# Expert steps of a product-key expert layer: loops and index copies against a written-out stream over rings of six rows

### What is the reference?

```python
def peer(h, wq, keys, u_tab, v_tab):
    q = (xt @ wq).reshape(T, PEER_HEADS, 2, PEER_DK // 2)
    s = jnp.einsum('thpd,hpkd->thpk', q, keys)
    s_top, i_top = lax.top_k(s, PEER_TOPK)
    ...
    best, pos = lax.top_k(cand, PEER_TOPK)
    experts = jnp.take_along_axis(cidx, pos, axis=-1)
    gate = jax.nn.softmax(best, axis=-1)
    def one_chunk(args):
        xch, ech, gch = args
        act = jax.nn.gelu(jnp.einsum('chkd,cd->chk', u_tab[ech], xch))
        return jnp.einsum('chk,chkd->cd', gch * act, v_tab[ech])
```

### Which lines change?

POOL no longer copies indices: each gather reads its column of `expert` directly. Gathers of u and v alternate, u four rows ahead of v (`AHEAD`), over rings of six slots each (`NB`); `diag` keeps four (`NW`). The small gelu operations are done for two experts at a time (`PAIR`), in four DVE operations in another order of factors. All steps are written out with constant wait values; no `Fori` is left in the expert part. PE opens and closes `acc` with the flags of the first and last row's product, and the products by zeros go, as does the buffer `zeros`; ACT waits for the last `v_used` in place of the closing product. To make room, `best` moves into `scratch`, and the descriptor scratch of the software DMA queue is set to 4096 bytes a partition (it had the default of 16384).

```diff
-UR = VR = STEP
-IXB = 4
+PAIR = 2
+NB = 6
+AHEAD = 4
+NW = 4
+SCRATCH = 4096
...
+        def row_in(sems, n):
+            return sems[n % NB].sem, 16 * (n // NB + 1)
...
-                if n % 2:
-                    f["expert_steps"](l, s, t, at + n, 1)
-                    n += 1
-                if n < STEPS:
-                    with eng.Fori((at + n) // 2, (at + STEPS) // 2) as i:
-                        f["expert_steps"](l, s, t, i, 2)
+                for i in range(at + n, at + STEPS):
+                    f["expert_steps"](l, s, t, i, 1)
...
 # PE
-                for a in range(2):
-                    mm(acc[a][:, :], zeros[:, :], h2tok[:, t, 0:512], start=True, stop=False, skip_group_check=True)
...
+                for e in range(i * STEP, (i + 1) * STEP):
+                    row = vrow[:, e % NB, :]
+                    pe.wait_ge(*row_in(v_in, e))
+                    pe.wait_ge(diag_ready.sem, e + 1)
+                    first, last = e % NE == 0, e % NE == NE - 1
+                    mm(acc[0][:, :], diag[:, e % NW, :], row[:, 0:512], start=first, stop=last)
+                    mm(acc[1][:, :], diag[:, e % NW, :], row[:, 512:D], start=first, stop=last).then_inc(v_used.sem, 1)
...
 # ACT
+                for p in range(i * STEP // PAIR, (i + 1) * STEP // PAIR):
+                    act.wait_ge(poly_ready.sem, p + 1)
+                    ac(th[:, p % 2, :], poly[:, p % 2, :], ACT.Tanh, scale=GELU_S * GELU_C).then_inc(th_ready.sem, 1)
+                    act.wait_ge(w_ready.sem, p + 1)
+                    for j in range(PAIR):
+                        e = p * PAIR + j
+                        if e >= NW:
+                            act.wait_ge(v_used.sem, e - NW + 1)
+                        ac(diag[:, e % NW, :], ident[:, :], ACT.Copy, scale=wexp[:, p % 2, j:j + 1]).then_inc(diag_ready.sem, 1)
...
 # DVE, a pair p
+                        dve.wait_ge(*row_in(u_in, e))
+                        v.tensor_tensor_reduce(row, row, h2tok[:, t, :], 1.0, 0.0,
                                                ALU.mult, ALU.add, x[:, j:j + 1]).then_inc(u_used.sem, 1)
+                    dve.wait_ge(u_used.sem, (p + 1) * PAIR)
                     v.tensor_tensor(pol, x, x, ALU.mult).then_inc(gelu_step.sem, 1)
+                    dve.wait_ge(gelu_step.sem, 2 * p + 1)
+                    v.scalar_tensor_tensor(pol, pol, 1.0 / GELU_C, x, ALU.add, ALU.mult).then_inc(poly_ready.sem, 1)
+                    at = p * PAIR - q * NE
+                    v.tensor_tensor(g, x, gate[:, s, t, at:at + PAIR], ALU.mult).then_inc(gelu_step.sem, 1)
+                    dve.wait_ge(gelu_step.sem, 2 * p + 2)
+                    dve.wait_ge(th_ready.sem, p + 1)
+                    if p >= 2:
+                        dve.wait_ge(diag_ready.sem, (p - 1) * PAIR)
+                    v.scalar_tensor_tensor(w, th[:, p % 2, :], 1.0, g, ALU.add, ALU.mult).then_inc(w_ready.sem, 1)
...
 # POOL
+                pool.wait_ge(*v_ready.at("expert", l, s, t))
+
+                def u_row(k):
+                    e = q * NE + k
+                    if e >= NB:
+                        pool.wait_ge(u_used.sem, e - NB + 1)
+                    pool.indirect_dma_start(urow[:, e % NB, :], None, dram["u"],
+                                            bass.IndirectOffsetOnAxis(ap=expert[:, s, t, k:k + 1], axis=0)).then_inc(u_in[e % NB].sem, 16)
+
+                def v_row(k):
+                    e = q * NE + k
+                    if e >= NB:
+                        pool.wait_ge(v_used.sem, e - NB + 1)
+                    pool.indirect_dma_start(vrow[:, e % NB, :], None, dram["v"],
+                                            bass.IndirectOffsetOnAxis(ap=expert[:, s, t, k:k + 1], axis=0)).then_inc(v_in[e % NB].sem, 16)
+
+                for k in range(NE + AHEAD):
+                    if k < NE:
+                        u_row(k)
+                    if k >= AHEAD:
+                        v_row(k - AHEAD)
...
-        nc = bacc.Bacc("TRN2", target_bir_lowering=False, num_devices=1)
+        nc = bacc.Bacc("TRN2", target_bir_lowering=False, num_devices=1, dynamic_dma_scratch_size=SCRATCH)
```

More of the change, by code:

```diff
@@ L170, in build @@
         expert = sb("expert", [P, 2, TT, NE], U32)
[L171 to L178, removed]
+        urow = sb("urow", [P, NB, D])
+        vrow = sb("vrow", [P, NB, D])
+        dots = sb("dots", [P, 2, PAIR])
+        poly = sb("poly", [P, 2, PAIR])
+        th = sb("th", [P, 2, PAIR])
+        gx = sb("gx", [P, 2, PAIR])
+        wexp = sb("wexp", [P, 2, PAIR])
+        diag = sb("diag", [P, NW, P])
         iota16 = sb("iota16", [P, TOPK])
@@ L205, in build @@
         work = scratch[:, 4608:4608 + P]
+        best = scratch[:, 4736:4992].rearrange("p (t h k) -> p t h k", t=TT, h=HEADS)
         pq = scratch[:, 2560:3584].rearrange("p (a b n) -> p a b n", a=2, b=2)
@@ L230, in build @@
         p_ready = signal("p_ready")
-        u_in = [signal(f"u_in{i}", 16) for i in range(UR)]
-        v_in = [signal(f"v_in{i}", 16) for i in range(VR)]
-        ix_ready = signal("ix_ready")
+        u_in = [signal(f"u_in{i}", 16) for i in range(NB)]
+        v_in = [signal(f"v_in{i}", 16) for i in range(NB)]
         u_used = signal("u_used")
-        row_free = signal("row_free")
         poly_ready = signal("poly_ready")
@@ L388, in _ @@
             used = [0]
-            pe.sem_inc(v_used.sem, V_0)
             def take(*key):
@@ L864, in expert_steps @@
             def expert_steps(l, s, t, i, n):
-                for g in range(n):
-                    b = g if n == 2 else i % 2
-                    act.wait_ge(poly_ready.sem, i * n + (g + 1))
-                    ac(th[:, b, :], poly[:, b, :], ACT.Tanh, scale=GELU_S).then_inc(th_ready.sem, 1)
-                    act.wait_ge(w_ready.sem, i * n + (g + 1))
-                    for j in range(STEP):
-                        act.wait_ge(v_used.sem, i * n * STEP + (STEP * (g - 1) + j + 1 + V_0))
-                        ac(diag[:, j, :], ident[:, :], ACT.Copy, scale=wexp[:, b, j:j + 1]).then_inc(diag_ready.sem, 1)
+                for p in range(i * STEP // PAIR, (i + 1) * STEP // PAIR):
[7 more added lines that the diff above has]
+                        ac(diag[:, e % NW, :], ident[:, :], ACT.Copy, scale=wexp[:, p % 2, j:j + 1]).then_inc(diag_ready.sem, 1)
             def expert_end(l, s, t):
-                act.wait_ge(*full.at("acc", l, s, t))
+                act.wait_ge(v_used.sem, (peer_tiles.index((l, s, t)) + 1) * NE)
                 for a in range(2):
@@ L911, in _ @@
             done(v.memset(ones[:, :], 1.0))
-            done(v.memset(zeros[:, :], 0.0))
             done(v.memset(upad[:, :, :], 0.0))
@@ L1236, in expert_steps @@
                 q = peer_tiles.index((l, s, t))
-                for g in range(n):
-                    b = g if n == 2 else i % 2
-                    x, pol, w = dots[:, b, :], poly[:, b, :], wexp[:, b, :]
-                    for j in range(STEP):
-                        dve.wait_ge(u_in[j].sem, i * 16 * n + (16 * g + 16))
-                        v.tensor_tensor_reduce(urow[:, j, :], urow[:, j, :], h2tok[:, t, :], 1.0, 0.0,
+                for p in range(i * STEP // PAIR, (i + 1) * STEP // PAIR):
+                    x, pol, w, g = dots[:, p % 2, :], poly[:, p % 2, :], wexp[:, p % 2, :], gx[:, p % 2, :]
+                    for j in range(PAIR):
+                        e = p * PAIR + j
+                        row = urow[:, e % NB, :]
+                        dve.wait_ge(*row_in(u_in, e))
+                        v.tensor_tensor_reduce(row, row, h2tok[:, t, :], 1.0, 0.0,
```

57 lines of the change are left out of this document (1 added, 56 removed).

### Where does the old version spend its time?

One profiled execution on the slowest core, in us unless ns is written; L12 is line 12 of the kernel. 1 busy time (PEld: TensorE's weight loads), 2 busy tenths in 40 slices (PEclk: granted clock), 3 DMA queues, 4 the chain that ended last, 5 costly groups with the idle time before them and its releaser, 6 DMA issues.

```text
span 3928.9 us, 31801 instructions
## 1 busy us (share of the span) xinstructions
PE 2789.3 (71%) x8036; PEld 1497.8 (38%) x8036; DVE 1954.1 (50%) x4964; ACT 588.1 (15%) x1510; POOL 1749.9 (45%) x1732
## 2 busy tenths in 40 slices
PE   7786745967877886478787677678756266667677
PEld 2464633623333454233353232255446022222222
DVE  0234496475456647823545444425437744444443
ACT  0122001112222110011111111112200011111111
POOL 0000005666566643245566677710000377767775
PEclk9785867988888998799898888886588688888888
DMA  8120216988878875399789899931011499989998
GB/s 294 70 97 0 87 53 224 384 303 294 291 267 304 294 280 207 130 380 374 274 320 331 299 332 350 332 128 54 1 54 54 143 333 336 339 292 337 336 337 292
DMA packets 244558, 943.55 MB, mean 240 GB/s; under 512 B 27451, under 2 KB 31198, under 8 KB 228704
## 3 DMA queue, kind: packets, MB, share of 16 engines
q0 software_dynamic: 221184, 805.40, 57.3%
q1 hardware_dynamic: 23264, 136.80, 9.5%
HBM read 941.05 MB, written 1.05 MB: 240 GB/s over the span
## 4 chain that ended last, share of the span: by engine, by line
PE 38%; DVE 18%; DMA 16%; issue 15%; POOL 10%; ACT 1%; POOLq 1%; SPq 0%; DVEq 0%; ACTq 0%
DMA vrow<-in_v_dram,ix 15%; PE acc L672 9%; PE acc L673 8%; POOL vrow L1312 5%; POOL urow L1303 4%; PE bank L490 4%; PE bank L424 3%; DVE urow L1243 2%; PE bank L526 2%; PE bank L612 2%; PE obank L545 2%; PE bank L634 2%; DVE scratch L1171 1%; PE bank L534 1%; PE bank L493 1%
## 5 line engine op out<-in xcount | busy, mean ns | idle before, releaser
L672 PE MATMUL acc<-vrow,diag 128*128 128x512 f32 x1536 | 953.5, 707 | 614.7 <-DMA vrow<-in_v_dram,ix 604.8
L1243 DVE CUSTOM_DVE_ANT_0 urow<-urow,h2tok 128x1024 f32<-128x1024 f32 x768 | 925.7, 1225 | 714.6 <-DMA urow<-in_u_dram,ix 705.0
L1303 POOL DMA_INDIRECT urow<-in_u_dram,ix x768 | 817.1, 1064 | 682.5 <-DVE dots L1243 363.8
L1312 POOL DMA_INDIRECT vrow<-in_v_dram,ix x768 | 849.3, 1106 | 334.2 <-issue 213.2
L673 PE MATMUL acc<-vrow,diag 128*128 128x512 f32 x1536 | 894.0, 667 | 0.0
L672 PEld LDWEIGHTS acc<-vrow,diag 128*128 128x128 f32 x1536 | 320.6, 222 | 1076.4 <-issue 762.9
L1296 POOL COPY ix<-expert 128x4 uint32 (+1 forms) x192 | 83.5, 435 | 1145.9 <-DVE expert L1213 1145.2
L673 PEld LDWEIGHTS acc<-vrow,diag 128*128 128x128 f32 x1536 | 336.8, 219 | 456.0 <-issue 456.0
L876 ACT ACTIVATE diag<-ident,wexp 128x128 f32<-128x128 f32 x768 | 296.3, 399 | 1014.3 <-PE acc L673 987.1
L634 PE MATMUL bank<-hT,w_sb 128*128 128x256 f32 x768 | 182.4, 399 | 45.5 <-ACT hT L745 27.0
L424 PE MATMUL bank<-w_sb,cvec 128*2 128x256 f32 x768 | 173.6, 385 | 49.8 <-DMA w_sb<-in_mod_dram 49.8
(11 more groups left out here) (196 smaller groups left out, 2086.5 us busy)
## 6 DMA issues: line engine op xcount, KB each, us to landing
w_sb<-in_mod_dram SPq DMA_DIRECT2D x48, 1024.0 KB, 6.7
w_sb<-in_in_dram SPq DMA_DIRECT2D x34, 1024.0 KB, 5.1
w_sb<-in_wq_dram SPq DMA_DIRECT2D x24, 1024.0 KB, 4.8
w_sb<-in_out_dram SPq DMA_DIRECT2D x12, 1024.0 KB, 4.8
urow<-in_u_dram,ix POOLq DMA_INDIRECT x768, 5.9
vrow<-in_v_dram,ix POOLq DMA_INDIRECT x768, 6.2
mixT<-in_keys_dram SPq DMA_DIRECT2D x3, 1024.0 KB, 4.8
scratch<-in_fdft_dram SPq DMA_DIRECT2D x2, 1280.0 KB
```

Of the source, the lines that this page charges most:

```text
L672: mm(acc[0][:, :], diag[:, j, :], vrow[:, j, 0:512], start=False, stop=False, skip_group_check=True)
L1243: v.tensor_tensor_reduce(urow[:, j, :], urow[:, j, :], h2tok[:, t, :], 1.0, 0.0, ALU.mult, ALU.add, x[:, j:j + 1]).then_inc(u_used.sem, 1)
L1303: pool.indirect_dma_start(urow[:, j, :], None, dram["u"], bass.IndirectOffsetOnAxis(ap=ix[:, b, j:j + 1], axis=0)).then_inc(u_in[j].sem, 16)
L1312: pool.indirect_dma_start(vrow[:, j, :], None, dram["v"], bass.IndirectOffsetOnAxis(ap=ix[:, b, j:j + 1], axis=0)).then_inc(v_in[j].sem, 16)
```

### What were the times without the change?

| what | value |
|---|---|
| median of 3 runs | 3935.58 us (3930.41 to 3937.45) |
| profiled execution, span from first to last instruction | 3928.9 us |
| instructions | 31801 |
| busy, share of the span | PE 71%, DVE 50%, ACT 15%, POOL 45% |
| gathers | 768 of u, 768 of v; 805.40 MB on the software queue |
| mean granted TensorE clock | 0.828 of full speed |

### What happened to the run time?

Run time went down by 8.1%.

The changed kernel takes 3614.58 us (median of 3, 3603.52 to 3627.47) against 3935.58: ratio 0.9186, 95% interval 0.9148 to 0.9224, 321 us less. The profiled execution has a span of 3601.7 us, 327 under the 3928.9 of before. The forecast was 3695 us, with 3640 to 3750 as its own band and 3610 to 3800 as the whole range.

The account below looks back on a forecast made before the run. POOL's own work was taken to bound the kernel, DMA engines close behind. Terms 108 + 28 + 45 + 15 + 40 + 14 - 7 = 243 us off 3935.6 gave 3693, stated as 3695; band 3640 to 3750, range 3610 to 3800.

Parts of the forecast that it names:

- POOL's own work sets the pace: Alone steps: POOL's issues, copy and gaps make 12.05 of 12.5 us; dropping the copy saves 1.14 us per step.
- The rival that packets set the pace (4): Alone step stays 12.5 us; only starts, ends and boundaries pay: 3848 us, chance 0.05.
- follows the dots and not the table, so I leave the sum at 8.5 us: POOL's issues when u and v alternate: 0.9 us extra length per step stays, eight issues still total 8.5 us.
- The rivals built on the rule that every gather may meet a dot (2 and 5): Every gather meets a dot: 3786 us, chance 0.15; each dot holds one gather for its whole length: 3995 us, chance 0.04.
- DMA 11.0 to 11.7.: Alone steps: at 381 to 358 GB/s the DMA engines allow 11.0 to 11.7 us per step.
- Rival 1: DMA engines bind at 358 GB/s: step 11.7 us, gain 78 instead of 108, 3723 us, chance 0.20.
- Steady step 11.4, 98 steps, 108 us: Alone steps, 64 in the last stage and 34 in the middle: 1.1 us less each, 108 us.
- Starts, 10 us each: Start of a stage: six slots get 19 gathers out against 12, 10 us, 8 in the first; three starts, 28 us.
- Ends, 9 us each: End of each of six tiles: last v issues sooner, zero-weight matmuls gone, 9 us each; 45 us in all.
- Shared steps, 40 us: First stage, 45 steps between projections and top-k labels: six slots recover 0.9 of 2.2 us PE wait, 40 us.
- Pairs, 7 us: DVE's small operations per pair add 0.8 us a step, hidden alone; nine top-k steps lose 7 us.
- Unrolling and scratch, nothing: Written-out steps and the smaller descriptor scratch were costed at nothing.

Follow-up runs that it names:

- b_direct: Kernel before with direct index reads alone, POOL's steps written out for it, other engines' loops kept: 3848.14 us, ratio 0.9799.
- a_psum: Changed kernel with a tile's tokens copied by DVE into two PSUM banks, where dots read them; shared steps have three banks instead of five: 3527.75 us, ratio 0.8967.
- a_ring4: Changed kernel with rings of four slots for u and v instead of six: 3714.98 us, ratio 0.9444.
- f_psum: Changed kernel with tokens in PSUM and the small gelu operations for four experts instead of two: 3493.30 us, ratio 0.8866.
- a_blocks_psum: Changed kernel with tokens in PSUM and gathers in blocks of four u and four v instead of alternating: 3561.49 us, ratio 0.9052.
- a_diag6: Changed kernel with six diagonal slots instead of four and the descriptor scratch at 3072 bytes: 3599.99 us, ratio 0.9149.
- a_buf4: Changed kernel with four buffers of each small tile (dots, poly, th, gx, wexp) instead of two: 3617.64 us, ratio 0.9192.
- b_unroll: Kernel before with all steps written out on POOL, PE, ACT and DVE, nothing else changed: 3922.85 us, ratio 0.9981.
- a_ixcopy: Changed kernel with the index copy put back on POOL before every fourth u row, gathers reading the copy: 3686.39 us, ratio 0.9371.

### Why was the prediction right, and where it was not?

The direction and the bound (POOL's own work) held; the likeliest time was 80 us too high. That the range took it in is in part luck, for the terms erred both ways. In the last stage, 52 of the 64 steps (the 17th to the 121st u gather of each tile) gained 116 us where 1.1 a step made 57. The other 12 steps with the start, the boundary and the ends gained 30 us where 46 were forecast. In the middle stage the 30 shared steps with the start gained 49 us against 24. The signs named beforehand failed too: the alone step was to be 11.2 to 11.6 us, and the gathers about 1.06 us. By its own steps:

*POOL's own work sets the pace.* Right. b_direct removes only the copy and its wait, and the steady step of the last stage falls from 12.5 to 11.7 us; in the changed kernel eight gathers with their gaps are the whole step of 10.0. The rival that packets set the pace (4) fell.

*The extra length of gathers "follows the dots and not the table, so I leave the sum at 8.5 us".* This is the step that failed. The first half was right: a dot that takes its tokens from PSUM lengthens nothing (a_psum). The second half was not: the extra length isn't a constant per dot. When a dot starts just behind a gather it costs the gather nothing, and in alternation the kernel can stay in such a phase for most of a tile, at 8 x 1.24 to 1.27 us. My bound for this case, 9.9 us, stood in the working, but I gave it no weight. The rivals built on the rule that every gather may meet a dot (2 and 5) erred the other way. The rule of the Trainium skill ("SBUF — State Buffer", section "Who interferes with whom") held; what it did to the time hung on phase. That the phase keeps itself, because a dot starts when a row lands and landings follow the gathers, is my reading of the timeline and wasn't tried by itself.

*"DMA 11.0 to 11.7."* Wrong. 381 GB/s was no ceiling: in that window PE is busy 80.00 of 80 us, so PE may have set the flow, and the engines' share of 1.00 only looked like an end. The engines move 417 GB/s in the changed kernel's alone steps and 420 in a_psum's. Nor is the share proportional to what is moved: 336 GB/s at 0.93, 381 at 1.00, 417 at 1.02. Rival 1 fell, and with it the limit of about 358 GB/s from the Trainium skill ("DMA: Bandwidth & Descriptors", "Specifications"), for one core working by itself.

*Steady step 11.4, 98 steps, 108 us.* Mis-sized. 10.0 us in most of the last stage (10.3 on average over its 52 steady steps) and 11.2 in the middle one. This term carries most of the error: at these steps 64 x 2.23 and 34 x 1.33 make 188 us.

*Starts, 10 us each.* Too high: 34 us after the first u gather of the last pass 17 gathers are out where I had 19 (12 before), and 16 in the other two passes. The first v row comes 9.3 and not 26.5 us after the first u row; POOL waits 4.99 us for the first dot where I had some 7.7, but four of the first eight gathers are long (up to 2.95 us), which I had not counted.

*Ends, 9 us each.* From the last u gather to the end it is 10 us less, but three v gathers fewer stand behind it. From the eighth-last u gather to the end, with the same gathers left to issue, it is 6.3 us less (49.2 to 42.9), of which two steps at the new pace make 4.5.

*Shared steps, 40 us.* The wait that I named went from 2.2 to 0.75 us per step (16.4 over 22), more than I took, but the step fell by only 0.7 us instead of 0.9, as I read it because DVE took over. a_ring4 gives back 51 us of the first stage and 46 of the middle stage's shared steps.

*Pairs, 7 us.* Mis-sized: 34 us (f_psum). The chain's price was right, its second copy takes 0.84 us (1120.73 to 1121.57 in the changed kernel's timeline), but I charged it to nine top-k steps, and the 23 us of the first stage are more than nine steps of 0.8 us can make. That DVE sets the pace in the attention and convolution steps too, once v rows no longer hold them, fits this and wasn't tried by itself.

*Unrolling and scratch, nothing.* Right: 7 us, and no measurable difference.

The gain isn't a sum of its parts. Direct index reads are worth 82 us alone. On top of the rest, undoing them costs 72 us, undoing six slots 100 and undoing alternation 109; undoing pairs gains 71 (34 where no dot can hold up a gather). Alternation decides whether the alone steps can reach 10.0 us: in blocks they take 11.3 to 11.5 in all three tiles that have them, and 10.0 to 10.2 where no dot can hold up a gather (a_blocks_psum). Left open: what tips a tile into one regime or the other. a_diag6 and a_buf4 differ from the changed kernel in little and their last stages are 24 and 18 us longer. The flags in place of the products by zeros, the end of `row_free`, and `AHEAD` were not tried by themselves.

### What carries over to other kernels?

When a queue's own instructions set the pace, look at their durations one by one beside the engine that stretches them: a mean of 1.18 us was a floor of 0.94 with collisions, and taking the other operand from PSUM removed them in both orders of issue. An experiment can also work through such collisions instead of its own cost: a copy that adds 0.2 us came with 1.4 us a step of longer gathers. A busy share of 1.00 of the DMA engines is a ceiling only if nothing else is full in that window. When a wait is removed from steps that several engines share, charge every instruction added on the next engine in line to all of them.

### What did the runs show of the hardware beside this?

- A gather of 128 rows of 4 KB costs POOL 0.94 us and 0.30 us to the next one, in a loop or written out (b_unroll), and with its indices read from the copy or directly (b_direct). In a_psum one core gathered 420 GB/s that way.
- Not only dots hold gathers up. At the start of a pass, gathers of up to 2.95 us stand beside DVE's routing operations, in a_psum too:

```profile
2905.46 2.29 DVE L1191 TENSOR_TENSOR scratch<-scratch,iota 128x2048 f32<-128x2048 f32 x1
2905.61 2.95 POOL L1275 DMA_INDIRECT urow<-in_u_dram,expert  x1 [0.30 <-issue]
...
2910.11 2.29 DVE L1194 TENSOR_REDUCE scratch<-scratch 128x128 f32<-128x2048 f32 x1
...
2911.19 0.94 POOL L1275 DMA_INDIRECT urow<-in_u_dram,expert  x1 [0.30 <-issue]
```

  The first gather ends 0.81 us after the operation with two SBUF operands, as with the dots. The last begins inside a reduction of the same length with one operand and isn't held, in all three passes.
- TensorE's granted clock rose from 0.84 to 0.97 in the last stage. In the alone stretches of the changed kernel it is 1.00 (the 2.4 GHz level), where v rows come one by one every 2.5 us and PE's waits add up to 43.5 us in 200; before, with rows in fours and 92.5 us of waits in 300, it was 0.86. In two other traces it goes with the order of the rows and not with the pace: a_blocks_psum takes 10.0 us a step in blocks and has 0.89 (2900 to 3100 us), a_ixcopy 11.6 us in alternation and has 1.00 (3000 to 3200 us), though PE waits for v rows about as long in both (67.1 and 64.6 us).
